# The block series of the RWKV solve: (I + Y squared)(I + Y) in two steps

## The edit

Two steps take the place of three: Q = G + X G, then Q + X² Q. For X² as a product the transposed X is needed too, so turn 4 makes it with four more 64x64 products into the free last 128 columns of its bank, and the copy from PSUM takes 512 columns in place of 384. X² is made at the start of turn 5, into bank 2, and copied by ScalarE into a tile of its own. Turn 7 is gone, and step 6 now writes Z and W; on VectorE it stands where step 7 stood.

```diff
-        XG = [sb(f"x_and_g{s}", [P, 3 * P]) for s in range(2)]
+        XG = [sb(f"x_and_g{s}", [P, 4 * P]) for s in range(2)]
+        X2 = sb("x_squared", [P, 2, 64])
+        XT = [xg[:, 3 * P:4 * P].rearrange("p (h n) -> p h n", h=2) for xg in XG]
...
                             for r, rc in enumerate(HALVES):
                                 mm(step(i, r, 64 * hh, 64), LO[i % 2][rc, hh, :], ET[i % 2][rc, hh, :], start=True, stop=True)
+                            for r, rc in enumerate(HALVES):
+                                mm(step(i, r, 3 * P + 64 * hh, 64), ET[i % 2][rc, hh, :], LO[i % 2][rc, hh, :], start=True, stop=True)
...
                     if k == 5:
                         pe.wait_ge(xg_copied, i + 1)
+                        if i >= 1:
+                            pe.wait_ge(x2_copied, i)
+                        for hh in range(2):
+                            for r, rc in enumerate(HALVES):
+                                last = mm(ps[HALVES[r], 2, 64 * hh:64 * hh + 64], XT[i % 2][rc, hh, :], X[i % 2][rc, hh, :], start=True, stop=True)
+                        last.then_inc(x2_ready, 1)
                     else:
-                        pe.wait_ge(q_added, 2 * i + k - 5)
+                        pe.wait_ge(x2_copied, i + 1)
+                        pe.wait_ge(q_added, i + 1)
                     for hh in range(2):
                         for r, rc in enumerate(HALVES):
-                            rhs = G[i % 2][rc, hh, :] if k == 5 else Q[rc, hh, :]
-                            last = mm(out(i, r, k, P * hh, P), X[i % 2][rc, hh, :], rhs, start=True, stop=True)
+                            lhsT, rhs = (X[i % 2], G[i % 2]) if k == 5 else (X2, Q)
+                            last = mm(out(i, r, k, P * hh, P), lhsT[rc, hh, :], rhs[rc, hh, :], start=True, stop=True)
...
                 akv(i)
                 turn(i, 2)
-                turn(i - 1, 7)
                 turn(i, 3)
...
-                a = 0 if i < NPT else P
+                a, b = (0, 4 * P) if i < NPT else (P, 3 * P)
                 for rc, bank in read_parts(i):
-                    last = copy(XG[i % 2][rc, a:3 * P], ps[rc, bank, a:3 * P], ACT.Copy)
+                    last = copy(XG[i % 2][rc, a:b], ps[rc, bank, a:b], ACT.Copy)
...
+            def x_squared(i):
+                if not 0 <= i < NPT:
+                    return
+                act.wait_ge(x2_ready, i + 1)
+                if i >= 1:
+                    act.wait_ge(q_ready, 2 * i)
+                copy(X2[:, :, :].rearrange("p h n -> p (h n)"), ps[:, 2, 0:P], ACT.Copy).then_inc(x2_copied, 1)
...
                 power(i, 0)
+                x_squared(i - 1)
                 power(i, 1)
...
                 inverse(i, 0)
-                solved(i - 1, 6)
                 inverse(i, 1)
                 mask(i + 1, 2)
                 mask(i + 1, 3)
-                solved(i - 1, 7)
+                solved(i - 1, 6)
                 inverse(i, 2)
```

More of the change, by code:

```diff
@@ L516, in rwkv_solve @@
     names = ("rows_ready", "rows_copied", "scores_ready", "sc_masked", "masked", "akv_ready", "akv_copied", "power_ready", "power_copied",
-             "e_ready", "e_added", "xg_ready", "xg_copied", "q_ready", "q_added", "w_rows", "w_ready", "w_copied", "scores_read", "first_loaded", "vec", "act_own")
+             "e_ready", "e_added", "xg_ready", "xg_copied", "x2_ready", "x2_copied", "q_ready", "q_added", "w_rows", "w_ready", "w_copied", "scores_read", "first_loaded", "vec", "act_own")
     with S.stage(*names) as (block, sb, (rows_ready, rows_copied, scores_ready, sc_masked, masked, akv_ready, akv_copied, power_ready, power_copied,
-                                         e_ready, e_added, xg_ready, xg_copied, q_ready, q_added, w_rows, w_ready, w_copied, scores_read, first_loaded, vec, act_own)):
+                                         e_ready, e_added, xg_ready, xg_copied, x2_ready, x2_copied, q_ready, q_added, w_rows, w_ready, w_copied, scores_read, first_loaded, vec, act_own)):
         KA = [sb(f"scores_ka{s}", [P, 2, 64]) for s in range(2)]
@@ L663, in turn @@
                     last.then_inc(xg_ready, 1)
-                elif k <= 7:
+                elif k <= 6:
                     if i == NPT:
@@ L811, in solved @@
                 if i == NPT:
-                    if k == 7:
+                    if k == 6:
                         dve.wait_ge(xg_copied, i + 1)
@@ L816, in solved @@
                     return
-                dve.wait_ge(q_ready, 3 * i + k - 4)
-                if k == 7:
+                dve.wait_ge(q_ready, 2 * i + k - 4)
+                if k == 6:
                     for rc, q in out_parts(i, k):
-                        V.tensor_tensor(by_head(Z[rc, i, :]), g[rc, :, 64:P], by_head(q)[:, :, 64:P], ALU.add)
+                        V.tensor_tensor(by_head(Z[rc, i, :]), Q[rc, :, 64:P], by_head(q)[:, :, 64:P], ALU.add)
                     for rc, q in out_parts(i, k):
-                        ins = V.tensor_tensor(by_head(WP[i % 2][rc, :]), g[rc, :, 0:64], by_head(q)[:, :, 0:64], ALU.add)
+                        ins = V.tensor_tensor(by_head(WP[i % 2][rc, :]), Q[rc, :, 0:64], by_head(q)[:, :, 0:64], ALU.add)
                     own(ins, w_rows)
```

## The program it belongs to

```python
def step(S, inp):
    r_t, w_t, k_t, v_t, kk_t, a_t = inp
    sa = jnp.einsum('bhij,bhj->bhi', S, -kk_t)
    S = (S * w_t[:, :, None, :] + sa[..., :, None] * (kk_t * a_t)[..., None, :]
         + v_t[..., :, None] * k_t[..., None, :])
    return S, jnp.einsum('bhij,bhj->bhi', S, r_t)
```

## Baseline

| what | value |
|---|---|
| time, median of 3 runs | 5032.1 us (5007.73 to 5041.26) |
| the profiled execution's own time | 5002.29 us |
| its span | 5000.6 us |
| busy, whole span: TensorE, VectorE, ScalarE | 90%, 44%, 32% |
| stretch 243 to 249 us, inside a solve: TensorE, VectorE, ScalarE busy | 5.75, 4.18, 2.56 of 6.00 us |
| granted TensorE clock in that stretch | 1.00 |
| from one tile's step 7 to the next one's (237.28 to 243.98 us) | 6.70 us |

### Its profile

The page is one execution under the profiler, slowest core; times in us unless marked ns, Lnnn a source line. Parts: engine busy times, 40 slices in busy tenths (PEclk is TensorE's granted clock), DMA queues, the critical chain, the costliest instruction groups (busy, mean ns, idle before and its releaser), DMA issues. The chain is left out here.

```text
span 5000.6 us, 76694 instructions
## 1 busy us (share of the span) xinstructions
PE 4483.4 (90%) x29968; PEld 3069.9 (61%) x29968; DVE 2223.9 (44%) x4666; ACT 1620.0 (32%) x3854; POOL 713.3 (14%) x938
## 2 busy tenths in 40 slices
PE   6889898878989989999969998887799899899999
PEld 2556656556756657777426566565567566577774
DVE  2365555245534463534223555552455344625342
ACT  2333333345533341211023332333355333411110
POOL 0010010000000005543000100100000000055430
PEclk9999999999999999999989999999999999999999
DMA  5000110210011103232241101102100121032322
GB/s 211 25 14 25 29 15 16 86 48 20 16 53 65 63 25 132 87 112 78 67 169 26 14 25 29 15 15 86 48 20 16 53 75 57 31 123 86 112 80 67
DMA packets 150456, 291.47 MB, mean 58 GB/s; under 512 B 53268, under 2 KB 79124, under 8 KB 144742
## 3 DMA queue, kind: packets, MB, share of 16 engines
q1 hardware_dynamic: 149976, 281.75, 17.7%
q10 hardware_dynamic: 112, 4.72, 0.3%
HBM read 239.08 MB, written 52.06 MB: 58 GB/s over the span
## 5 line engine op out<-in xcount | busy, mean ns | idle before, releaser
L1009 PE MATMUL banks<-hT,w_piece 128*128 128x384 f32 x1536 | 550.7, 501 | 1.3 <-ACT raw L1113 1.1
L2178 PE MATMUL banks<-hT,w_piece 128*128 128x384 f32 x1152 | 389.6, 493 | 16.9 <-DMA w_piece<-in_w_cols 15.4
L1009 PEld LDWEIGHTS banks<-hT,w_piece 128*128 128x128 f32 x1536 | 281.8, 194 | 171.1 <-issue 15.7
L2178 PEld LDWEIGHTS banks<-hT,w_piece 128*128 128x128 f32 x1152 | 216.4, 192 | 171.7 <-issue 20.6
L2467 PE MATMUL banks<-hT,w_gate 128*128 128x288 f32 x1152 | 301.3, 412 | 17.5 <-DMA w_gate<-in_w_cols 17.5
L2467 PEld LDWEIGHTS banks<-hT,w_gate 128*128 128x128 f32 x1152 | 222.7, 194 | 80.8 <-DMA w_gate<-in_w_cols 18.1
L2524 PE MATMUL banks<-hT,mergedT 128*128 128x512 f32 x576 | 247.5, 592 | 0.0
L1951 DVE SCALAR_TENSOR_TENSOR keysT<-banks,gains,rstd 64x128 f32<-64x128 f32 (+1 forms) x272 | 112.1, 412 | 260.3 <-ACT rstd L1865 257.7
L2570 DVE TENSOR_TENSOR gate_quarters<-gate_kept,banks 128x288 f32<-128x288 f32 x144 | 65.4, 454 | 329.2 <-PE banks L2467 326.2
L2533 ACT ACTIVATE gate_kept<-banks 128x288 f32<-128x288 f32 x144 | 59.1, 410 | 457.0 <-PE banks L2467 457.0
L2467 PE MATMUL banks<-h_sums,w_gate_sums 128*128 128x288 f32 x768 | 194.2, 406 | 0.2 <-POOL w_gate_sums L2443 0.2
(11 more groups left out here) (369 smaller groups left out, 9196.6 us busy)
## 6 DMA issues: line engine op xcount, KB each, us to landing
w_gate<-in_w_cols SPq DMA_DIRECT2D x96, 512.0 KB, 4.3
w_piece<-in_w_cols SPq DMA_DIRECT2D x68, 512.0 KB, 4.4
w_ada<-in_w_ada SPq DMA_DIRECT2D x12, 2048.0 KB, 9.9
w_branch<-in_w_br SPq DMA_DIRECT2D x96, 256.0 KB, 2.8
y_branch<-y_gated SPq DMA_DIRECT2D x12, 1152.0 KB
sb_cached_keysT<-in_sbkT SPq DMA_DIRECT2D x8, 1024.0 KB, 7.3
sb_cached_values<-in_sbv SPq DMA_DIRECT2D x8, 1024.0 KB, 5.2
hT<-in_w_out SPq DMA_DIRECT2D x4, 2048.0 KB, 10.8
```

The costliest lines, as they stand in the source:

```text
L1009: last = mm(dst, w[0 if kind in ("k", "v") else 1][:, k, :], hT[:, k, c], start=(k == 0), stop=(k == KD - 1))
L2178: last = mm(ps[:, bank[n], 0:TG], w[wn % 3][:, k, :], hT[:, k, TG * g:TG * g + TG], start=(k == 0), stop=(k == KD - 1))
```

## Measured

New time over old: 1.006, so slower.

| | before | after |
|---|---|---|
| time, median of 20 runs | 5010.3 us (4988.51 to 5043.69) | 5042.78 us (5023.86 to 5055.65) |
| span of the profiled execution | 5000.6 us | 5038.2 us |
| one tile in steady state, median from one copy of X and G to the next | 6.70 us | 7.04 us |
| the eight solves together | 511.9 us | 533.2 us |
| all the rest of the profiled span | 4488.8 us | 4504.9 us |

The ratio is 1.006, 95% interval 1.0044 to 1.0076: the kernel became slower, by 22 to 38 us.

The account below looks back on a forecast made before the run. TensorE, nearly always occupied and in program order, was taken to bound the solve stage; +0.29 to +0.33 us a tile from added products and longer copy, less savings, times 64 gave 19 to 21 us: 5052 us, range 5022 to 5080.

Parts of the forecast that it names:

- The removed step: Third step, before the next tile's inverse product on TensorE: of its 0.66 us only about 0.1, or 0.06, comes off.
- The transposed products: Eight added 64x64 instructions on TensorE's queue that make X transposed: claimed to add 0.22 us a tile.
- The longer copy: Copy of X and G growing from 384 to 512 columns, TensorE already waiting for its end: adds 0.11 us a tile.
- X squared: Eight added 64x64 instructions on TensorE, 0.22 us; the 0.16 us wait for the power copy is set against later arrival.
- The sum: Net change of a solve-stage tile: 0.22 + 0.22 + 0.11 - 0.16 - 0.10 = +0.29 us, or +0.33; times 64, 19 to 21 us.
- The rival to the other side: Addition before the last inverse product comes earlier, 0.66 us return nearly whole: tile saves 0.25 us, 5016 us; no separate chance.

## Afterwards

### Why the prediction was right, and where its terms were not

**The outcome and its main cause.** The kernel went from 5010.3 to 5042.78 us, a ratio of 1.006 (1.0044 to 1.0076). The main cause is the transposed X, which X squared needs as an operand: four more products (eight instructions on TensorE) ahead of ScalarE's copy from PSUM, and that copy at 512 in place of 384 columns. Both lie on the chain that one tile hands to the next. Products and wide copy added to the old kernel made its tile 7.04 us in place of 6.70, and the eight solves 531.9 us in place of 511.9. Taken out of the changed kernel they gave back 6.70 us, 511.5 us and a ratio of 1.0003. The changed kernel has 7.04 us and 533.2 us. These 21 us are two thirds of the 32 us between the medians; the rest is taken up below, under the rest of the program.

**The removed step: right in kind, mis-sized.** The forecast said that the third step lay before a product that had to wait for VectorE in any case, so that of its 0.66 us only about 0.1, or 0.06, would come off. With the step taken out alone the tile stayed at 6.70 us, and a pause of 0.66 us stood in its place: nothing came off. The forecast took the 0.12 us between the end of the addition and the next load as time that could be saved. In the run without the step, where TensorE stood idle at this place, the addition ended at 240.52 and the load began at 240.63; so 0.11 us is the hand-over itself, from the end of the one to the start of the other, and was not there to be saved. The Trainium skill, in "Perfetto Trace Analysis", section "Identifying the Most-Contended Engine", says that the busy share of matmuls on TensorE is not a good measure of how near a kernel is to the roofline, the engine's best rate; the trace agrees, with 5.75 of 6.00 us busy in the solve before and 0.42 us of products that could go without a gain.

**The transposed products: right.** 0.22 us was forecast from the spacing of their loads, and 0.23 us measured with them added alone. No pause takes them up: G is made after them, and ScalarE's copy waits for G, 0.78 us in place of 0.55. Whether they would cost less behind G, with a copy of their own, was not run.

**The longer copy: right.** 0.11 us was forecast, and 0.11 us measured, as the difference of 7.04 and 6.93 us. The Trainium skill, "ScalarE: Activation LUTs", section "Step-by-step: what each stage is for", gives one element per cycle and lane, 0.833 ns measured. By that, 128 more columns are an estimate of 107 ns, and the trace agrees, 597 against 490 ns.

**X squared: the term that failed.** The forecast charged 0.22 us for its products and set against it the 0.16 us that TensorE waited for the power copy, 0.06 us net. Added alone it cost nothing, 6.70 us a tile. What starts the second power is ScalarE's list: the copy of X and G, three copies of rows, then the power copy. The room beside that list was 0.24 us, measured by moving the power copy ahead of the row copies (a tile fell from 7.04 to 6.80 us), and not the 0.16 us that stands in the profile's bracket. The bracket counts from the end of the last weight load, yet a load can start while the one ahead of it still runs: in the kernel after, the loads of the second power start at 245.69, while the seven loads ahead of them, from 245.41, last for 0.35 us, to 245.76.

**The sum.** With the measured terms it is +0.23 + 0.11 + 0 + 0 = +0.34 us a tile. The forecast of +0.29 to +0.33 us came as near as it did by luck, as two small terms went wrong against each other: 0.06 us too much for X squared, 0.06 to 0.10 us too much given back for the removed step. Times 64 the forecast was 19 to 21 us, and the solves grew by 21.4 us. The factor 64 is rough: of the eight intervals from copy to copy in a solve, six grew by 0.34 us (but for three of the 48 in the kernel before that took 6.77 to 7.06 us), the seventh by 0.30 (6.22 to 6.52) and the last, to the tile of samples, by 0.03 (5.65 to 5.68); the eight starts, each up to the first copy, took 2.7 us more together.

**The rival to the other side** had the removed 0.66 us come back nearly whole, for 5016 us. The run without the third step excludes it. There the addition starts 0.57 us after the loads of the product ahead of it (239.66 to 240.23), with VectorE idle for 0.64 us; in the kernel before it was 0.57 us too (236.72 to 237.29), with the addition of Q in between. The addition starts when its products end, not when Q leaves VectorE free.

**The base.** The forecast of 5052 us stood on a median of 5032.1 us over three runs; over twenty it is 5010.3. Its 20 us of growth is below the 32 us between the two medians and just below the lower end of the interval, 22 us. That 5052 lies only 9 us above the measured 5042.78 is luck: the base was 22 us too high and the growth 12 us too low.

**The rest of the program.** Outside the solves the program is the same in all kernels, yet it took 4488.8 us in the profile before and 4504.9 us after. These 16 us follow, roughly, the mean granted TensorE clock of the profiled execution, and not the change. The kernel with X squared alone had solves of 511.9 us as before, and yet 4507.6 us outside them.

| granted clock | rest of the span, us | kernel |
|---|---|---|
| 0.960 | 4490.8 | products, wide copy, power copy first |
| 0.960 | 4500.3 | transposed products alone |
| 0.959 | 4488.8 | before |
| 0.958 | 4496.5 | changed, without the transposed X |
| 0.957 | 4504.9 | changed |
| 0.957 | 4507.7 | products and wide copy added |
| 0.957 | 4507.6 | X squared alone |
| 0.955 | 4512.6 | third step taken out |

Whole times go the same way: among the twenty runs of the changed kernel the two at 0.960 took 5023.86 and 5027.66 us, and the four at 0.953 from 5051.54 to 5055.65 us. So the 11 us by which the medians differ beyond the solves are likely clock too; as the clocks of the twenty runs of the kernel before are not known, this is not shown.

### What to carry to other kernels

Before a product is taken out of a pipelined loop, look at what the next instruction on that engine waits for: if that comes from another engine no earlier than the product ends, the product was a filler and its time turns into a pause. Fewer dependent steps pay only where those steps are the chain; here they stood beside a chain of powers, copies, inverse products and additions, and the cheaper series asked for an operand made on that chain. For each added instruction ask on which stretch between two hand-overs it falls: the same eight 64x64 instructions cost 0.23 us at one place of the tile and nothing at another.

Before a difference between two whole times is put down to a change, compare executions of the same granted clock, and look at the changed stretch by itself: of 38 us between the two spans 21 were in the solves and 16 elsewhere.

### What the runs showed of the hardware that was not expected

- The idle time of TensorE's weight loads understates the room: 0.16 us in the bracket, 0.24 us when the wait was taken away.
- The hand-over from VectorE's addition to the load that needs it took 0.11 us (240.91 to 241.02, and 240.52 to 240.63 without the third step), but that from the addition of Q to step 7 in the kernel before 0.06 us (237.22 to 237.28). From ScalarE's power copy to the second power it was 0.05 us (241.98 to 242.03 in the kernel before).
- The time of one and the same kernel followed its granted clock closely: in the changed kernel 5023.86 us at 0.960 and 5055.65 us at 0.953.
- Of two brackets at one place in the kernel after, 0.66 us by ScalarE for the load and 0.55 us by VectorE for the product, the second named what ended the pause: the copy had ended 0.43 us before the load, the addition 0.11 us.
- ScalarE's copies overlap: the next one starts 0.50 us after the copy of 0.60 us began (243.81 to 244.31). A list of copies is shorter than the sum of their durations.
